# Two transformer blocks on one core: the weights' split moved from two to three units ahead of the product

## The edit

From unit 9 (HEAD) on, the list has the split of every unit three units ahead of its product, in front of a unit and nowhere else: ahead of unit u stands `split_to(u + 3)`. The extra places at the end of the "ahead" products are gone. Up to unit 8 the splits stay two ahead. Slots and raw buffers stay four. The order on ACT, DVE and SP follows, since all of them run through the same list; PE's order stays.

```diff
@@ -25,6 +25,7 @@
 NFIRST = 4
 NSPL = 4
 AHEAD = 2
+HEAD = 9
@@ -339,17 +340,15 @@
-    def product(name, mid={}, end_first=False, ahead=0, open_end=False):
+    def product(name, mid={}, end_first=False, open_end=False):
         for j, u in enumerate(chunks[name]):
-            yield from split_to(u + AHEAD)
+            yield from split_to(u + (AHEAD if u < HEAD else AHEAD + 1))
             if j in mid:
                 yield from mid[j]()
             yield "unit", name, j, u
             if end_first and u == chunks[name][-1]:
                 yield "end", name, 0, 0
             yield from tick()
-            if u == chunks[name][-1]:
-                yield from split_to(u + ahead)
         if not end_first and not open_end:
             yield "end", name, 0, 0
@@ -364,18 +363,16 @@
-    def woven(halves, mid={}, then={}, ahead=0):
+    def woven(halves, mid={}, then={}):
...
-            yield from split_to(u + AHEAD)
+            yield from split_to(u + (AHEAD if u < HEAD else AHEAD + 1))
             if i in mid:
                 yield from mid[i]()
             yield "unit", name, j, u
             yield from tick()
-            if u == chunks[halves[1]][-1]:
-                yield from split_to(u + ahead)
@@ -400,10 +397,10 @@
     for name in ("gr", "pu", "mq", "mk", "mv"):
-        yield from product(name, ahead=AHEAD + 1 if name in ("gr", "mv") else 0)
+        yield from product(name)
     moba = False
     for n in range(6):
-        yield from product(f"gt{n}", ahead=AHEAD + 1)
+        yield from product(f"gt{n}")
```

More of the change, by code:

```diff
@@ L416, in order @@
         spawn(("mixed_first", "mixed_second")[n])
-    yield from woven(("wo0", "wo1"), ahead=AHEAD + 1)
+    yield from woven(("wo0", "wo1"))
     yield from drain()
@@ L424, in order @@
     yield from product("f0dn0", {10: drain})
-    yield from product("f0dn1", ahead=AHEAD + 1)
+    yield from product("f0dn1")
     yield from do("sum1")
@@ L444, in order @@
     spawn("decay")
-    yield from product("vf", ahead=AHEAD + 1)
+    yield from product("vf")
     yield from product("kf")
@@ L451, in order @@
         yield from product(name)
-    yield from product("vsw", ahead=AHEAD + 1)
+    yield from product("vsw")
     for n in range(4):
-        yield from product(f"gg{n}", ahead=AHEAD + 1)
+        yield from product(f"gg{n}")
     yield from drain("fox")
```

## The program it belongs to

```python
    for l in range(DEPTH):
        h = rmsnorm(x, norm_mix_pre[l])
        proj = h @ w_in[l]
        gq, gk, gv, gg1, gr, pu, mq, mk, mv, gates = jnp.split(proj, splits, axis=-1)
        ya = gla_mixer(gq, gk, gv, gg1, gr, gla_w_g2[l], gla_b_g[l], gla_norm[l]) @ w_branch_a[l]
        yb = pool_mixer(pu, pool_w[l], pool_scale[l]) @ w_branch_b[l]
        yc = moba_mixer(mq, mk, mv) @ w_branch_c[l]
        gs = jax.nn.sigmoid(gates).reshape(B, T, N_BRANCH, D)
        mixed = gs[:, :, 0] * ya + gs[:, :, 1] * yb + gs[:, :, 2] * yc
        x = x + rmsnorm(mixed @ w_out[l], norm_mix_post[l])
        h = rmsnorm(x, norm_ffn_pre[l])
        f = (jax.nn.silu(h @ ffn_w_gate[l]) * (h @ ffn_w_up[l])) @ ffn_w_down[l]
        x = x + rmsnorm(f, norm_ffn_post[l])
```

## Baseline

| what | value |
|---|---|
| median of 3 runs | 1060.59 us (1060.51 to 1061.08) |
| the profiled execution | 1059.73 us |
| its span, first to last instruction | 1057.8 us |
| PE busy | 1045.4 us of it |
| DVE busy | 768.1 us |
| ACT busy | 593.6 us |
| granted clock of PE, mean | 0.998 |
| weights read by q1 | 209.61 MB |

### Its profile

How to read it: one execution, slowest core, us unless ns; L and a number is a source line. 1 busy time by engine, 2 the same in 40 slices (tenths; PEclk the granted TensorE clock), 3 DMA queues, 4 the chain that set the end, 5 groups by cost and what they waited for, 6 DMA issues and landing times.

```text
span 1057.8 us, 16450 instructions
## 1 busy us (share of the span) xinstructions
PE 1045.4 (99%) x6468; PEld 939.3 (89%) x6468; DVE 768.1 (73%) x1299; ACT 593.6 (56%) x974; POOL 32.9 (3%) x49
## 2 busy tenths in 40 slices
PE   8999999999999999999999999999999999999997
PEld 8898878889999989999898899898888989999986
DVE  5787766888888855768787555968777657888854
ACT  6643675466555644555555445646755447555642
POOL 0000500010000000000000001000000000000000
PEclk9999999999999999999999999999999999999999
DMA  8755547655666766677787569534365445666662
GB/s 282 234 180 149 203 168 244 201 192 184 201 201 204 238 188 199 202 258 215 253 280 225 174 204 318 192 117 137 134 246 181 141 139 197 202 200 201 219 196 80
DMA packets 64040, 210.91 MB, mean 199 GB/s; under 512 B 7547, under 2 KB 15155, under 8 KB 63068
## 3 DMA queue, kind: packets, MB, share of 16 engines
q1 hardware_dynamic: 63820, 209.61, 61.0%
q10 hardware_dynamic: 144, 0.26, 0.1%
HBM read 206.41 MB, written 5.27 MB: 200 GB/s over the span
## 4 chain that ended last, share of the span: by engine, by line
PE 90%; DVE 4%; ACT 3%; DMA 1%; issue 1%; SPq 0%; POOL 0%; POOLq 0%; DVEq 0%; ACTq 0%
PE ps L940 22%; PE ps L923 13%; PE ps L924 13%; PE ps L925 13%; PE ps L942 11%; PE ps L931 3%; PE ps L934 3%; PE ps L933 3%; PE ps L987 1%; PE ps L1120 1%; PE ps L1106 1%; PE ps L1035 1%; DMA x<-in_x 1%; DVE wlo L1740 1%; DVE wlo_b L1740 1%
## 5 line engine op out<-in xcount | busy, mean ns | idle before, releaser
L940 PE MATMUL ps<-hT,whi_b 128*128 128x512 f32 x1056 | 346.8, 383 | 0.0
L942 PE MATMUL ps<-hT,wlo_b 128*128 128x256 f32 x1056 | 288.1, 273 | 0.0
L1740 DVE TENSOR_TENSOR wlo<-raw,whi 128x1024 fp32r<-128x1024 f32 x176 | 216.1, 1240 | 83.6 <-ACT whi L1377 83.0
L1377 ACT ACTIVATE whi<-raw 128x1024 fp32r<-128x1024 f32 x176 | 182.7, 1054 | 106.9 <-PE ps L925 79.6
L1740 DVE TENSOR_TENSOR wlo_b<-raw,whi_b 128x1024 fp32r<-128x1024 f32 (+2 forms) x184 | 219.6, 1199 | 28.6 <-ACT whi_b L1377 27.9
L940 PEld LDWEIGHTS ps<-hT,whi_b 128*128 128x128 f32 x1056 | 199.9, 189 | 28.6 <-issue 1.3
L942 PEld LDWEIGHTS ps<-hT,wlo_b 128*128 128x128 f32 x1056 | 203.3, 193 | 0.0
L1377 ACT ACTIVATE whi_b<-raw 128x1024 fp32r<-128x1024 f32 (+2 forms) x184 | 187.4, 1028 | 27.2 <-PE ps L925 13.7
L1464 ACT ACTIVATE f_small_part<-ps 128x512 f32<-128x512 f32 x66 | 39.6, 599 | 139.8 <-PE ps L942 139.8
L923 PE MATMUL ps<-whi,hT 128*128 128x512 f32 (+1 forms) x256 | 99.0, 387 | 0.4 <-DVE wlo L1740 0.4
L923 PE MATMUL ps<-whi,f_hid_hi 128*128 128x512 f32 x256 | 97.2, 380 | 0.0
(11 more groups left out here) (360 smaller groups left out, 1623.9 us busy)
## 6 DMA issues: line engine op xcount, KB each, us to landing
raw<-in_wflat SPq DMA_DIRECT2D x355, 512.0 KB, 4.2
wide<-scratch SPq DMA_DIRECT2D x4, 512.0 KB, 6.3
m_w<-in_cmp_k_w SPq DMA_DIRECT2D x4, 512.0 KB, 6.8
m_w<-in_cmp_v_w SPq DMA_DIRECT2D x4, 512.0 KB, 6.1
m_alibi<-in_c_alibi SPq DMA_DIRECT2D x1, 1536.0 KB, 9.7
x<-in_x SPq DMA_DIRECT2D x2, 512.0 KB, 7.4
m_memT<-in_memT SPq DMA_DIRECT2D x1, 1024.0 KB, 7.4
m_memx<-in_mem SPq DMA_DIRECT2D x1, 1024.0 KB, 9.5
```

Source lines behind the costliest of these rows:

```text
L940: e.matmul(o[:, :], hi[:, k, c], xs.hl(k0 + k), start=first and k == 0, stop=False, skip_group_check=True)
L942: r = e.matmul(o[:, 0:256], lo[:, k, c], in_turn(xs.h(k0 + k)), start=False, stop=last and k == kt - 1, skip_group_check=True)
L1377: e.activation(slot(whi, u)[:, w], raw[u % NRAW][:, w], ACT.Copy).then_inc(*w_hi.did(u, c))
L1740: e.tensor_tensor(slot(wlo, u)[:, w], raw[u % NRAW][:, w], slot(whi, u)[:, w].bitcast(F32), ALU.subtract).then_inc(*w_lo.did(u, c))
```

## A guess before measuring

PE bounds the kernel, so only its matmul starts matter. Losses of 1.6, 0.95, 1.05, 1.05 less gains of 0.5 and 0.4 give +3.75 us on 1059.73, 1063.5; with 0.86 for the median, 1064.4 us, range 1060.5 to 1067.3.

## Timing with the edit

The edit hardly moved the run time (+0.45%).

The changed kernel takes 1064.82 us (median of 5 runs, 1064.3 to 1066.59) against 1060.59 of the kernel before (5 runs): +4.2 us, a ratio of 1.0045, 95% interval 1.0034 to 1.0056. The forecast was 1064.4, slower.

What follows compares the result with a forecast made beforehand.

Steps and rivals of the forecast that it cites:

- the six places that it priced: Decays +1.6, moba +0.95, sel +1.05, win +1.05, sum0 (236.16) -0.5 and vf (647.92) -0.4 us.
- What bounds the kernel; 1.2 us at most to gain from earlier weights: PE, busy 99% of the span; its three waits for lower weights cost 0.46, 0.32 and 0.41 us.
- Decays: Units 11 to 20: DVE's first sum queues behind unit 15's subtraction, PE's first level starts at 65.80: +1.6 us.
- the upper bound of 2.5: Decays: up to 2.5 us lost if units 14 and 15 also hold up ACT's table loads.
- Moba, sel, win: Softmax blocks: moved splits delay DVE's copy and normalisation, so PE waits: +0.95, +1.05 and +1.05 us.
- Gains at 236.16 and 647.92: PE's wait for x at 236.16 shrinks, -0.5 us; weights come a step earlier at 647.92, -0.4 us.
- Elsewhere ACT's copies moved past steps are covered: Other places: a unit keeps PE busy 2.6 us, against 1.06 on ACT and 1.16 on DVE; no loss.
- SP's loads, no cost: Moba's biases load about 2 us later with just enough slack: 0, bounds 0 to 0.5 us.
- Slack hides it: Rival: steps behind moved splits have room, only PE's old waits go: -1.7 us, 1058.9 us; chance 0.12.
- Softmax alone: Rival: the decays' loss goes, only the three softmax blocks lose: 1062.8 us; chance 0.14.
- Everything at its upper bound: Rival: all losses at their upper bounds, +6.7 us, with further small waits at the norms: 1067.3 us; chance 0.10.
- The clock: Rival: a new PE idle time drops the clock to 1.2 GHz, 5 us of matmuls take 10: 1069 us; chance 0.02.

Runs made afterwards that it cites:

- the last version: Kernel before with ACT's copies three ahead from unit 9 except 276, 277, 292, 293; DVE's subtractions and fetches only at 72 and 226 to 229: 1057.84 us, 0.9979.
- the first run: Kernel before with splits three ahead only for units 9 to 20, the decays alone: 1062.07 us, ratio 1.0016.
- the fourth run: Kernel before with splits three ahead for all units from 9 on except the decays, softmax and hT stretches: 1059.24 us, ratio 0.9991.
- the second run: Kernel before with splits three ahead only in the softmax blocks, units 41 to 52 and 244 to 259: 1064.8 us, ratio 1.0039.

## Review

### Why the prediction was right, and where it wasn't

The sign and the size were right: +3.8 us forecast between the medians, +4.2 measured. It was not luck of the sum: the six places that it priced came to 3.77 against 3.75, each within 0.11. But the body lost 4.73, 0.98 more than the 3.75; that the medians came within 0.4 us of the forecast is partly luck of the heads.

- *What bounds the kernel; 1.2 us at most to gain from earlier weights.* The bound on PE was right, the ceiling wrong. Other waits of PE for DVE also shrink when ACT's copy is ready early: the last version gained 2.55 us in the body, of which 1.15 at the two waits in moba and vf, 0.64 at sum0, and 0.67 at 691.58 and 796.18. The ceiling of 1.2 had counted only waits that bore the name of the weights; the gain of 0.5 at 236.16, which the sum itself took, already lay outside it.
- *Decays.* Right, and shown by the first run. One detail failed: I took the 0.46 of 55.95 as gone. It stayed (0.28 idle), and unit 18 waited too. Both are reset by the wait at L1032, so the sum isn't touched. The part that the late landing plays was measured by moving the loads: 1.08 of 1.6. The hold-up of ACT's table load by unit 14, which the upper bound of 2.5 had as a possibility, did happen (1.95 us), but the later landing of unit 15 covered it.
- *Moba, sel, win.* Right in size and in mechanism; the run with ACT alone three ahead shows that DVE's place is the cause. In moba I expected a second wait at L1106; the first took it all, since its delay (to 160.08) already brings PE to L1103 at 163.86, when the rows (ready at 163.76) are there. The working took 1.07 us for the subtraction of unit 49, where it had 1.15 for the others; the 0.08 us change nothing.
- *Gains at 236.16 and 647.92.* Right, and they stood alone in the fourth run.
- *"Elsewhere ACT's copies moved past steps are covered": the step that failed.* I covered them by the length of a unit, 2.6 us, against one copy and one subtraction. At 822.01 and 882.36 the step behind the split is not weights but hT of PE's very next unit, and it has no unit of cover. ACT's copy of unit 280 waited 0.75 us for its slot, DVE's subtraction followed, and PE's start moved by 0.67; 0.31 of it came back at the wait for `diag`, which leaves 0.36 us there, and 0.61 at the second place: the 0.97 us missing in the sum. I had put these small waits only into the upper bound.
- *SP's loads, no cost.* Right in cost: nothing in PE's starts between 64 and 147 us speaks against it. The reason was only half right. Less the 3.19 us of head and decays, the biases of moba were issued 1.9 us later than before (127.07 against 125.19), but landed 1.0 us earlier (133.96 against 134.93).
- *Rivals.* "Slack hides it" fell by the second run. "Softmax alone" fell by the first. "Everything at its upper bound" was right in one part only, the small waits at the norms. The clock: the granted clock stayed at its upper level, 2.4 GHz, through the new waits. In the windows around them it is 1.00 (also around the waits of sel, win and both places of hT), columns as stretch, length, busy times by engine, clock, DMA share and GB/s:

```profile
64.00:70.00 6.00, 4.72 (x49) 4.41 (x48) 5.29 (x12) 5.36 (x5) 0.00 (x0) 1.00 0.60 183
156.00:162.00 6.00, 4.52 (x33) 3.63 (x32) 3.86 (x5) 5.05 (x7) 0.00 (x0) 1.00 0.54 165
```

Nothing here went against the in-order reading of ACT and DVE, on which the sum rested (the Trainium skill, Perfetto Trace Analysis, section Per-engine timelines): DVE's 3.22 us idle until 46.86 with the first sum of decays behind is the plainest row of it, since that sum had its last input, ACT's logarithm, from 44.84 on.

### What to carry to other kernels

Moving preparatory work one unit earlier on an engine that runs in order is not free because the engine has idle time: look at what stands directly behind the new place, what the moved work waits for there, and whether the bounding engine needs that next step within one unit. Where two engines prepare in a chain, move the first (here ACT) early and leave the second where it blocks nothing; here the second then found its input ready, and PE gained 0.87 us instead of losing 4.7. When a change has local effects of both signs, subtract start times of the bounding engine instruction by instruction; the losing and the gaining places then separate, and the gaining ones can be kept alone. Where a trial takes a change in one stretch only, the border of the stretch is a place of its own: here it doubled a subtraction and cost about 1 us in each of three runs.

### What the runs showed of the hardware that was not expected

The head, up to unit 8, is the same program in all kernels, yet by PE's start at 30 us the profiled executions spread over 2.1 us: from 0.56 earlier than in before to 1.57 later. In the profiled execution of after PE waited 2.3 us at L902, and the granted clock fell behind it, with only 25 records of matmuls in 5 us; in before, after 1.75 us at the same place, it didn't. The same stretch after, and then before:

```profile
11.00:16.00 5.00, 4.48 (x25) 4.51 (x26) 4.97 (x10) 4.71 (x10) 0.00 (x0) 0.66 1.01 382
```

```profile
11.00:16.00 5.00, 5.00 (x46) 5.00 (x46) 4.63 (x10) 4.42 (x8) 0.00 (x0) 1.00 1.03 377
```

Within the stretch, after, the granted clock stands at 0.50 from 12 to 15 us. 0.66 is a mean over both levels, 1.2 and 2.4 GHz. The clock fell so in 5 of the 12 profiled executions, after among them (mean 0.66 or 0.67 in this stretch): behind waits of 1.98, 2.25, 2.28, 2.33 and 2.35 us at this place. In the other 7 it stayed at 1.00, behind waits of 1.16 to 2.11 us. So idle time of PE can cost clock in this kernel, as the rival of the clock feared, but it did so in the head, where the change doesn't act. The length of the wait isn't all that decides: a wait of 1.98 us stands on both sides (the decays alone, where the clock fell, and all other units, where it didn't), and with ACT alone three ahead it was 2.11 without a fall. What else does stays open. The five reach PE's start at 30 us 0.98 to 1.57 us later than before, the other seven between 0.56 earlier and 0.30 later; the rival had put a fall at 5 us.

This bears on every comparison of medians here. Of the 64 executions of the kernel before that were taken beside the experiments, the 28 with a mean granted clock of 0.998 or more have a median of 1059.44 us, the 36 with 0.997 or less one of 1060.91. Where in those executions the clock was lost isn't recorded, but the difference is of the size that the head shows, and larger than most of the effects that the subtraction of PE's starts tells apart.
